# Attention's first keys, queries and values loaded during the projection's last sweep, in memory that both stages share

### What is the reference?

```python
h = modulate(rms_norm(x), mod[:, 0], mod[:, 1])
proj = h @ P["w_in"]                                   # heads of branches A, B, C and the gates
aq, bq, cq, gates = split_queries(proj[..., :Q_COLS], P, rope)
ak, av, bk, bv, ck, cv = split_keys_values(proj[..., Q_COLS:], P, rope)
...                                                    # the same for the context tokens, joined to the keys
ya = sweep_query_blocks(lambda b, qb: gqa_attend(qb, k_a, v_a), aq)       # 8 heads, 2 key heads
yb = sweep_query_blocks(lambda b, qb: diff_attend(qb, k_b, v_b, ...), bq) # 4 differential head pairs
yc = windowed_latent(cq, ck, cv, xck, xcv, P["c_sink"])                   # 8 heads in a window
x = x + mod[:, 2] * merge_branches(ya, yb, yc, gates, P)
...
x = x + mod[:, 5] * hier_moe(...)
```

### Which lines change?

The stage's shared memory is made earlier. `stage_layer` takes the place of `stage_behind_heads` and holds the projection too, so `wide` and `rows` exist while it runs. The projection puts its buffers there: the three raw buffers, the first x tile and `x_square` in `rows` (which they fill), five of the six split slots in `wide` (which they fill); the sixth slot stays its own.

In the sixth sweep, behind the loads and stores of the step `s == 4`, SP issues A's first set: four key loads and two query loads into the place of the split slots 0 and 1 (last read by the fifth sweep), and the value load into the place of the first raw buffer. It waits before that for the stores of all heads and of the fifth sweep's values, for the end of the fifth sweep's matmuls, and for the last split of the weights. A's first set of buffers lies at these places for the whole of branch A; branch C still uses the old ones.

At the start of attention the seven loads of the first set are gone, and `scalar_first` with them. TensorE's waits for the identity and for the sum of its halves move behind the second step's scores, ahead of the first transposes. The first keys and queries lie in the half of `wide` where B's second head pair goes, so `load_kv(1, 1, None)` moves from B's `sync_first` to the start of B's `sync`, behind A's stores and C's first loads on SP, with a wait for A's last scores.

```diff
-    w_raw = [sb(f"w_raw{b}", [P, KP, COLS]) for b in range(RAWS)]
-    w_split = sb("w_split", [P, SLOTS, 2, KP, COLS], F32R)
+    w_raw = [ahead.rows[:, b * D:(b + 1) * D].rearrange("p (k n) -> p k n", k=KP) for b in range(RAWS)]
+    w_split = [ahead.wide[:, a:a + 2 * D].rearrange("p (c k n) -> p c k n", c=2, k=KP)
+               for a in (6 * D, 8 * D, 0, 2 * D, 4 * D)] + [sb("w_split", [P, 2, KP, COLS], F32R)]
...
-    xh = [sb(f"x_tile{b}", [P, D]) for b in range(RING)]
-    x_square = sb("x_square", [P, D])
+    xh = [ahead.rows[:, 3 * D:4 * D]] + [sb(f"x_tile{b}", [P, D]) for b in range(1, RING)]
+    x_square = ahead.rows[:, 4 * D:5 * D]
...
+            def load_first_head():
+                for b in range(2):
+                    sp.wait_ge(qk_out[b].sem, qk_out[b].done((n_heads + 1 - b) // 2 - 1))
+                    sp.wait_ge(v_out[b].sem, v_out[b].done(NT // 2 - 1))
+                sp.wait_ge(mm.sem, mm.done(first[VALUES] - 1))
+                sp.wait_ge(w_lo.sem, w_lo.done(SWEEPS * PIECES - 1))
+                for half in range(2):
+                    for rep in range(2):
+                        sp.dma_start(first_keys(ahead)[rep * HD:(rep + 1) * HD, half, :].bitcast(F32),
+                                     scr["qk"][PAIR_AK, half, 0, :, :]).then_inc(ahead.k_in.sem, 16)
+                    sp.dma_start(first_queries(ahead)[half * HD:(half + 1) * HD, :].bitcast(F32),
+                                 scr["qk"][PAIR_AQ, half, 0, :, :]).then_inc(ahead.q_in.sem, 16)
+                sp.dma_start(first_values(ahead), scr["v"].rearrange("(t p) n -> p t n", p=P)[:, :, 0:HD]
+                             ).then_inc(ahead.v_in.sem, 16)
...
                     if g >= 3:
                         store_heads(g - 3)
+                    if p == VALUES and s == 4:
+                        load_first_head()
...
+    if not banded:
+        keys, queries, values = ([first_keys(ahead), keys[1]], [first_queries(ahead), queries[1]],
+                                 [first_values(ahead), values[1]])
+        k_in[0], q_in[0], v_in[0] = ahead.k_in, ahead.q_in, ahead.v_in
...
             load(0, 0)
-        else:
-            load_keys(0, 0)
         load(0, 1)
-
-    def scalar_first(act):
-
-        _, _, load_rest, _ = loads(act)
-        load_rest(0, 0)
...
                 if exists(q):
+                    if not banded and isinstance(i, int) and (i, s) == (0, 1):
+                        pe.wait_ge(const_in.sem, const_in.done(0))
+                        pe.wait_ge(halves_ready.sem, halves_ready.done(0))
                     transposes(q, r)
...
-        else:
-            pe.wait_ge(const_in.sem, const_in.done(0))
-            pe.wait_ge(halves_ready.sem, halves_ready.done(0))
         bodies(pe, body)
...
         load_q(0, 1)
-        load_kv(1, 1, None)
 
     def sync(sp):
         load_kv, load_q, store = loads(sp)
+        sp.wait_ge(before_it.qk.sem, before_it.qk.done(before_it.last))
+        load_kv(1, 1, None)
         load_q(1, 0)
...
+def first_keys(ahead):
+    return ahead.wide[:, 6 * D:6 * D + 2 * T].rearrange("p (c n) -> p c n", c=2)
+def first_queries(ahead):
+    return ahead.wide[:, 6 * D + 2 * T:6 * D + 3 * T]
+def first_values(ahead):
+    return ahead.rows[:, 0:NT * HD].rearrange("p (t n) -> p t n", n=HD)
```

More of the change, by code:

```diff
@@ L204, in stream_rows, with stage_project @@
     return io["x"][0, ds(t * P, P), :]
-def stage_project(nc, io, scr, l, nq):
+def stage_project(nc, io, scr, l, nq, ahead):
     with Stage(nc, f"project{l}") as st:
@@ L213, in stage_project, with project_heads @@
         with ExitStack() as inner:
-            project_heads(nc, io, scr, l, nq, st, inner, ident, hT)
-def project_heads(nc, io, scr, l, nq, st, inner, ident, hT):
+            project_heads(nc, io, scr, l, nq, st, inner, ident, hT, ahead)
+def project_heads(nc, io, scr, l, nq, st, inner, ident, hT, ahead):
     def sb(name, shape, dt=F32):
@@ L384, in split @@
                         act.wait_ge(used.sem, used.done((p - 1) * 2 + q - 2))
-                act.copy(w_split[:, n % SLOTS, 0, :, :], w_raw[n % RAWS][:, :, :]).then_inc(w_hi.sem, 1)
+                act.copy(w_split[n % SLOTS][:, 0, :, :], w_raw[n % RAWS][:, :, :]).then_inc(w_hi.sem, 1)
             def heads_hi(g):
@@ L452, in split @@
                 dve.wait_ge(w_hi.sem, w_hi.done(n))
-                dve.tensor_tensor(w_split[:, n % SLOTS, 1, :, :], w_raw[n % RAWS][:, :, :],
-                                  w_split[:, n % SLOTS, 0, :, :].bitcast(F32), ALU.subtract).then_inc(w_lo.sem, 1)
+                dve.tensor_tensor(w_split[n % SLOTS][:, 1, :, :], w_raw[n % RAWS][:, :, :],
+                                  w_split[n % SLOTS][:, 0, :, :].bitcast(F32), ALU.subtract).then_inc(w_lo.sem, 1)
             def heads_lo(g):
@@ L630, in _ @@
                                 m = pe.matmul(acc[g % 2][:, :], hT[:, a, q * KP + k, t * P:(t + 1) * P],
-                                              w_split[:, n % SLOTS, c, k, :], start=(q == 0 and i == 0 and k == 0),
+                                              w_split[n % SLOTS][:, c, k, :], start=(q == 0 and i == 0 and k == 0),
                                               stop=(q == PIECES - 1 and i == 2 and k == KP - 1))
@@ L665, in __init__, with attend_gqa @@
         self.mask0 = (1 if t == 0 else 0) if banded and t < NL else None
-Attention = namedtuple("Attention", "sync_first scalar_first sync sync_last tensor scalar vector gpsimd qk pv yd last y_out")
+Attention = namedtuple("Attention", "sync_first sync sync_last tensor scalar vector gpsimd qk pv yd last y_out")
 AttentionBuffers = namedtuple("AttentionBuffers", "const_in ident keys queries values probs probsT out stat scores acc "
                               "halves halves_out")
-def attend_gqa(nc, io, scr, l, nq, st, shared, banded, first=None, before_it=None):
+def attend_gqa(nc, io, scr, l, nq, st, shared, banded, first=None, before_it=None, ahead=None):
     q_pair, k_pair, v_col, y_col = (PAIR_CQ, PAIR_CK, P, 2 * 512) if banded else (PAIR_AQ, PAIR_AK, 0, 0)
@@ L774, in sync_first @@
     def sync_first(sp):
-        load, load_keys, _, _ = loads(sp)
+        load, _, _, _ = loads(sp)
         if banded:
@@ L981, in vector @@
         finish(3, NS - 1)
-    return Attention(sync_first, scalar_first, sync, sync_last, tensor, scalar, vector, gpsimd, qk, pv, yd, 4 * NS - 1, y_out)
+    return Attention(sync_first, sync, sync_last, tensor, scalar, vector, gpsimd, qk, pv, yd, 4 * NS - 1, y_out)
 def lambda_init(l):
@@ L1255, in gpsimd, with stage_layer @@
         heads(pool, body)
-    return Attention(sync_first, None, sync, sync_last, tensor, scalar, vector, gpsimd, qk, pv, yd, NH * nq - 1, y_out)
-Ahead = namedtuple("Ahead", "wide rows h_in w_in out_in")
-def stage_behind_heads(nc, io, scr, l, nq, out):
+    return Attention(sync_first, sync, sync_last, tensor, scalar, vector, gpsimd, qk, pv, yd, NH * nq - 1, y_out)
+Ahead = namedtuple("Ahead", "wide rows h_in w_in out_in k_in q_in v_in")
+def stage_layer(nc, io, scr, l, nq, out):
     with ExitStack() as layer:
@@ L1275, in stage_behind_heads @@
                           [dma(f"hT_{n}_loaded") for n in ("hi", "lo")], [dma(f"w_loaded{b}") for b in range(3)],
-                          out_in)
+                          out_in, *[dma(f"first_{n}_loaded") for n in ("keys", "queries", "values")])
+            stage_project(nc, io, scr, l, nq, ahead)
             stage_attend(nc, io, scr, l, nq, ahead)
@@ L1310, in stage_attend @@
             st.sb("two_identities", [P, HD]), [st.sb(f"halves_out{b}", [P, P]) for b in range(2)])
-        a = attend_gqa(nc, io, scr, l, nq, st, shared, False)
+        a = attend_gqa(nc, io, scr, l, nq, st, shared, False, ahead=ahead)
         b = attend_b(nc, io, scr, l, nq, st, shared, a, ahead)
@@ L1335, in _ @@
             def _(act):
-                a.scalar_first(act)
                 a.scalar(act)
@@ L2620, in build @@
         nq = NT if l < DEPTH - 1 else NL
-        plan += [
-            lambda l=l, nq=nq: stage_project(nc, io, scr, l, nq),
-            lambda l=l, nq=nq: stage_behind_heads(nc, io, scr, l, nq, out),
-        ]
+        plan.append(lambda l=l, nq=nq: stage_layer(nc, io, scr, l, nq, out))
     with ExitStack() as Stage.whole_kernel:
```

### What did one profiled run look like?

How to read it: one execution, slowest core, us unless ns; L and a number is a source line. 1 busy time by engine, 2 the same in 40 slices (tenths; PEclk the granted TensorE clock), 3 DMA queues, 4 the chain that set the end, 5 groups by cost and what they waited for, 6 DMA issues and landing times. The chain is left out here.

```text
span 5070.6 us, 76041 instructions
## 1 busy us (share of the span) xinstructions
PE 4550.0 (90%) x25972; PEld 3785.4 (75%) x25972; DVE 3322.1 (66%) x5288; ACT 2468.4 (49%) x3061; POOL 1186.4 (23%) x921
## 2 busy tenths in 40 slices
PE   6998998897989887999976998999989987999995
PEld 4887877776778876887754887888867866788774
DVE  6653667676878557777768635677744336887776
ACT  3223555563232314777753225655633222777774
POOL 3650004400001012333333630044000001333333
PEclk8999999998999998999988998999999998999998
DMA  5646233264566566999995636333533344999998
GB/s 186 207 119 142 63 85 83 106 155 157 198 219 243 189 215 238 397 397 397 397 356 191 204 100 142 82 87 95 126 119 131 130 157 162 380 397 397 397 397 336
DMA packets 580495, 1087.91 MB, mean 215 GB/s; under 512 B 111604, under 2 KB 265364, under 8 KB 577256
## 3 DMA queue, kind: packets, MB, share of 16 engines
q1 hardware_dynamic: 527744, 916.51, 53.8%
q0 software_dynamic: 36272, 119.42, 6.4%
q10 hardware_dynamic: 16312, 49.81, 2.5%
HBM read 902.20 MB, written 183.43 MB: 214 GB/s over the span
## 5 line engine op out<-in xcount | busy, mean ns | idle before, releaser
L1716 PE MATMUL merge_acc<-ahead_wide,merge_w_split 128*128 128x512 f32 (+1 forms) x2880 | 643.4, 379 | 32.7 <-DVE merge_w_split L1631 19.4
L630 PE MATMUL project_proj_acc<-project_w_split,project_hT 128*128 128x512 f32 x2736 | 656.6, 397 | 5.0 <-DVE project_w_split L453 3.8
L1716 PEld LDWEIGHTS merge_acc<-ahead_wide,merge_w_split 128*128 128x128 f32 x2880 | 509.3, 192 | 142.2 <-issue 33.4
L630 PEld LDWEIGHTS project_proj_acc<-project_w_split,project_hT 128*128 128x128 f32 x2736 | 511.4, 190 | 114.5 <-DVE project_hT L483 5.4
L2413 DVE TENSOR_TENSOR experts_w_gate<-experts_raw_gate,experts_w_gate 128x2048 fp32r<-128x2048 f32 x146 | 372.7, 2561 | 286.6 <-ACT experts_w_gate L2309 286.4
L2288 POOL TENSOR_TENSOR experts_w_down<-experts_raw_down,experts_w_down 128x2048 fp32r<-128x2048 f32 x73 | 350.0, 4795 | 523.0 <-ACT experts_w_down L2309 523.0
L947 DVE TENSOR_REDUCE attend_stat<-attend_scores 128x1 f32<-128x1280 f32 (+2 forms) x288 | 305.8, 1062 | 232.7 <-PE attend_scores L848 229.2
L2460 PE MATMUL experts_gate_acc<-experts_w_gate,experts_rowsT 128*128 128x512 f32 x1752 | 433.9, 404 | 12.4 <-DVE experts_rowsT L2418 7.9
L2474 PE MATMUL experts_result_acc<-experts_w_down,experts_hiddenT 128*128 128x512 f32 x1752 | 430.0, 401 | 12.2 <-DVE experts_w_down L2413 12.2
L2460 PE MATMUL experts_up_acc<-experts_w_up,experts_rowsT 128*128 128x512 f32 x1752 | 420.6, 396 | 0.0
L2460 PEld LDWEIGHTS experts_gate_acc<-experts_w_gate,experts_rowsT 128*128 128x128 f32 x1752 | 328.7, 191 | 99.1 <-issue 19.4
(11 more groups left out here) (237 smaller groups left out, 8073.3 us busy)
## 6 DMA issues: line engine op xcount, KB each, us to landing
experts_raw_gate<-in_w_exp_gate_dram SPq DMA_DIRECT2D x146, 1024.0 KB, 14.0
experts_raw_up<-in_w_exp_up_dram SPq DMA_DIRECT2D x146, 1024.0 KB, 12.8
experts_raw_down<-in_w_exp_down_dram SPq DMA_DIRECT2D x146, 1024.0 KB, 11.4
ahead_rows<-in_w_merge_dram SPq DMA_DIRECT2D x120, 768.0 KB, 6.9
attend_keys<-qk SPq DMA_DIRECT2D x128, 320.0 KB, 5.7
merge_mod_w_ada<-in_w_ada_rows_dram POOLq DMA_DIRECT2D x80, 512.0 KB, 4.0
qk<-project_staged SPq DMA_DIRECT2D x74, 512.0 KB, 3.4
ye<-ahead_rows ACTq DMA_DIRECT2D x73, 512.0 KB, 6.3
```

Of the source, the lines that this page charges most:

```text
L630: m = pe.matmul(acc[g % 2][:, :], hT[:, a, q * KP + k, t * P:(t + 1) * P], w_split[:, n % SLOTS, c, k, :], start=(q == 0 and i == 0 and k ...
L1716: m = pe.matmul(acc[:, b, 0:w], w_split[b][:, a, k, :], hT[:, x, k, 0:w], start=(i == 0 and k == 0), stop=(i == 2 and k == KD - 1))
```

### What were the times without the change?

| | |
|---|---|
| median of 3 runs | 5071.03 us |
| lowest and highest | 5067.93 and 5076.37 us |
| the profiled execution, whole | 5072.16 us |
| its span, first to last instruction | 5070.6 us |
| mean granted TensorE clock | 0.954 of full speed |
| busy: TensorE / weight loads / VectorE / ScalarE / GpSimd | 90% / 75% / 66% / 49% / 23% |
| projection's last matmul, first score matmul, layer 0 | 424.8 and 441.04 us |
| the same, layer 1 | 3042.6 and 3059.72 us |

### What was expected?

TensorE, busy for 90% of the span, was taken to bound the kernel. Gains of 12.4 and 13.2 us at attention's start, 25.6 together, off 5072.16 us (5071.03 as median) gave 5046 us, range 5038 to 5058.

### Did it help?

Faster: a run takes 0.52% less time than it did.

The changed kernel takes 5046.78 us (median of 5 runs, 5044.91 to 5050.93). The kernel before has 5075.95 us as median of its 5 runs by then (5067.93 to 5076.56; the three of the table further up and two more). The ratio is 0.9948, with a 95% interval of 0.9935 to 0.9962: faster by 0.52%. The profiled execution is 5046.26 us, its span 5044.7 us, 25.9 us less than before.

A forecast was written before the change was run, and what follows sets the result against it.

The forecast's parts named there:

- The step that carries the sum: Start of attention: TensorE no longer waits for first keys, starting at 428.6 and 3046.5; gains 12.4 and 13.2 us.
- Restart: Start of attention: TensorE can start 0 to 0.5 us behind the stage's start, 0.25 taken.
- The identity: First row maximum: identity sum is ready at 430.41, needed at 431.1, so 0.7 us early and costs nothing.
- The second rival: Start of attention: the wait holds something besides the loads, so TensorE still waits; 5061 to 5072 us, chance 0.05.
- The first rival: Start of attention: TensorE's first instruction must be fetched, 1.8 us a layer, 3.7 together; 5050 us, chance 0.07.
- The last sweep: Projection's sixth sweep: value stores queue behind seven early loads on SP, yet no copy is late; cost nothing.
- The prediction's bound of about 1 us a layer from the lambda's landing: Last sweep: if the store took 14.7 us like the small lambda load, at most 1 us a layer beyond that.
- The moved pair: Branch B's second head pair, 3.28 MB loaded behind C's first loads, lands 21 and 10 us early; cost nothing.
- The slower rival: B's second head: its pair comes late, eating the gain from 43.9 us of transfer; 5085 us at 50, chance 0.03.
- The clock: Attention's first steps: TensorE's lower clock may gain or cost 2.6 us a layer; nothing in the sum.
- The fourth rival: Both layers: the clock stays up or rises early, 2.6 to 8 us less than 5046; below 5040, chance 0.03.

The follow-up runs named there:

- changed kernel, again: The changed kernel with no edit, run and profiled a second time beside later experiments; 5048.39 us, ratio 0.9953 to the kernel before.

### Why was the prediction right?

**The wait and what takes its place.** The step that carries the sum held: TensorE's start at 428.6 was forecast, 428.72 came, and the 13.2 us of layer 1 were 13.1 (26.2 less the 13.1 that layer 1 started with). Restart between 0 and 0.5 us, with 0.25 chosen, was 0.18 and 0.19. The identity, forecast as 0.7 us early, was 0.65 us early, and the experiment that puts it first shows it as the next wait. The second rival, that the change doesn't release TensorE, is out by the timeline; that it is the early loads that do it is shown by putting them back, in both layers and in one.

**Restart and code.** The first rival's price, 1.8 us a layer for a fetch, did not come: 0.18 and 0.19 us leave no room for a transfer, and from 424 to 432 and from 3029 to 3036 only SP's own data queue moved packets in the changed kernel, none of an instruction queue. The Trainium skill (Runtime: NRT & Kernel Launch, Instruction fetch mechanics) says that a jump outside of the instructions held forces a fetch. At these two jumps the trace shows no such wait; whether their targets were already held, no run shows.

**The last sweep.** Forecast: store issued on time, loads through at 400.4 and the store landed at 402.4, sixth copy not held. All three are in the rows of the changed kernel. The two runs on it show that the cause was rightly named: a store behind more loads is late, and the cost begins where ScalarE's 4.85 us are used up (9.1 us late, 4.3 us of waiting). The prediction's bound of about 1 us a layer from the lambda's landing was not needed.

**The moved pair.** Forecast: landed at 775 and 3359 in the time of the kernel before, with 21 and 10 us to spare; measured: 767 and 3331 in that of the changed kernel, whose second head comes 9.6 and 26.9 us earlier, with 20 and 11 to spare. The slower rival was priced from 43.9 us of transfer on; the run that moves the pair back shows the mechanism at work, with 29.7 us of waits and a time over the kernel before.

**The clock.** Here the sum chose nothing, with 2.6 us at each end. In the profiled pair layer 0 gave back 2.7 us and layer 1 nothing, so the term took 2.7 us off the gain, just at its bound. The table shows that it changes from run to run. That the profiled spans still differ by 25.9 us, close to the sum, is in part luck: without the 3.7 us between the merge and the experts of layer 0, which can't be put down to the change, it would be 22. The medians, 5046.78 against 5075.95, differ by 29 us, and in the later rounds by 25 (5048.39 against 5073.21). That the median came within 1 us of the 5046 forecast is luck too, since single runs of the changed kernel spread over 6 us and the kernel before went from 5071.03 to 5075.95. The fourth rival was not put consistently: less 2.6 us alone is 5043, inside the range, and only the far end of its 2.6 to 8 us leaves it.

**The small steps** of two to four microseconds (identity, loads at the last step) can be seen in a trace and not in the time: single runs of one kernel differ by 4 to 17 us.

### What carries over to other kernels?

Where a stage starts with a wait for loads whose data exist before the stage ahead ends, the gain is that wait, less the time from the last work to the next stage's start; read both from the timeline, and look for what comes next before you sum. The room for the early load has to be paid somewhere: follow each queue that the moved loads pass, find the cover of the one that stands behind (here some 6 us for the stores, which landed by 402 and would have held TensorE from about 408 on, and 20 and 11 us for B's keys), and keep away from its end. Do it where the transfer itself is the wait; ordering the same loads better gave 0.13% where loading ahead gave 0.5%.

### What did the runs show of the hardware?

A stage's first instructions on three engines start within 0.2 us of each other (428.53 ScalarE, 428.54 SP, 428.72 TensorE).

The lower clock (half of the upper) behind a gap of 3.7 to 17 us lasted very differently, for the same instructions and even for the same kernel: it was gone for good some 3 us behind TensorE's start (changed kernel, again, layer 0), or held for over 12 us (changed kernel, layer 0), which is the difference of 21.2 and 23.9 us in the table. TensorE's short waits right behind the restart count as well: with the gap ahead of the stage filled, the clock was still up at 433 and fell within 433 to 435, behind 2.46 us of idleness; with these filled as well it did not fall.

A wait of 4 us that opened in dense work cost more than itself here: 4.32 us of waiting in the last sweep were followed by 18 matmuls that took 2.29 us longer, at a granted clock of 0.50 and then 0.76.

A store issued behind 4.9 MB of loads on SP's queue took 13 us to land where 2.0 were usual.

SP's issuing slows behind many loads: four key loads of the moved pair, 3.2 us together for the later pairs, took 8.46 us to issue behind fourteen loads of branch C. What held SP the trace doesn't show; nothing was late for it here.
